# First feed-forward block: six half-width products per weight step become five, with one of 512 columns

### What is the reference?

```python
def _rms(x, g):
    inv = lax.rsqrt(jnp.mean(x * x, axis=-1, keepdims=True) + NORM_EPS)
    return x * inv * g

def _swiglu(x, w_gate, w_up, w_down):
    return (jax.nn.silu(x @ w_gate) * (x @ w_up)) @ w_down

def _layer(h, ...):
    h = h + 0.5 * _swiglu(_rms(h, p['g_ffn1']), p['w_ffn1_gate'], p['w_ffn1_up'], p['w_ffn1_down'])
    mix = _mixer(_rms(h, p['g_mix']), ...)
    h = h + mix
    h = h + 0.5 * _swiglu(_rms(h, p['g_ffn2']), ...)
```

### Which lines change?

In the first feed-forward block the 544 tokens are cut into 288 and 256 instead of twice 272. For the 256 tokens, the high weight meets the high and the low activations in one matmul of 512 columns, which fills a PSUM bank: the low products stand beside the high ones instead of being added to them by TensorE. The matmul of the low weight with the high activations of the 256 adds onto the low half of that bank. A step is then matmuls of 288, 288, 512, 288 and 256 columns, 1632 in all as in six times 272. VectorE takes such a tile out of PSUM with one operation over the 544 columns that lie together and one over the other 256 columns, and adds the two: for gate and up tiles with three operations in place of one, for down tiles with two, the last of them behind a wait for the one before. The other stages keep the old helper.

```diff
+WIDE, NARROW = 288, 256
...
+    x_both = inside("x_both", [2, KC, TOK], FR, rx, 0, RX)
+    x_hi, x_lo = x_both[:, 0, :, :], x_both[:, 1, :, :]
+    hid_both = inside("hid_both", [2, max(BLOCKS), TOK], FR, rh, 0, RH)
+    hid_hi, hid_lo = hid_both[:, 0, :, :], hid_both[:, 1, :, :]
+    low_part = inside("low_part", [2, NARROW], FP, rw, 14720, RW)
...
+    def whole_of(two):
+        return two.rearrange("p b n -> p (b n)")[:, 512 - WIDE:512 + NARROW]
+    def low_of(two):
+        return two.rearrange("p b n -> p (b n)")[:, 512 + NARROW:512 + 2 * NARROW]
...
                         dve.wait_ge(S.tile_done, t + r + 1 + 4 * i)
-                        nc.vector.tensor_tensor(halves(dst), src, halves(rstd[:, :]), ALU.mult).then_inc(S.evac, 1)
+                        nc.vector.tensor_tensor(low_part[:, r % 2, :], low_of(src), rstd[:, WIDE:TOK], ALU.mult)
+                        nc.vector.tensor_tensor(dst, whole_of(src), rstd[:, :], ALU.mult).then_inc(S.part_done, 1)
+                        dve.wait_ge(S.part_done, t + r + 1 + 4 * i)
+                        nc.vector.tensor_tensor(dst[:, WIDE:TOK], dst[:, WIDE:TOK], low_part[:, r % 2, :], ALU.add).then_inc(S.evac, 1)
...
                     dve.wait_ge(S.tile_done, t + m + 1)
-                    nc.vector.scalar_tensor_tensor(out=halves(h[:, m, :]), in0=dtile(t + m), scalar=0.5, in1=halves(h[:, m, :]),
+                    both = d[:, (t + m) % 2, :, :]
+                    nc.vector.scalar_tensor_tensor(out=h[:, m, :], in0=whole_of(both), scalar=0.5, in1=h[:, m, :],
+                                                   op0=ALU.mult, op1=ALU.add).then_inc(S.part_done, 1)
+                    dve.wait_ge(S.part_done, t + m + 1)
+                    nc.vector.scalar_tensor_tensor(out=h[:, m, WIDE:TOK], in0=low_of(both), scalar=0.5, in1=h[:, m, WIDE:TOK],
                                                    op0=ALU.mult, op1=ALU.add).then_inc(S.evac, 1)
...
+        def five(par, pos, nk, xh, xl, both, wait_x=None, value=0, ks=None, out=None):
+            out = d[:, par, :, :] if out is None else out
+            wide, narrow, low = out[:, 0, 512 - WIDE:512], out[:, 1, :], out[:, 1, NARROW:2 * NARROW]
+            for k in range(nk) if ks is None else ks:
+                if wait_x is not None:
+                    pe.wait_ge(wait_x, value + k + 1)
+                hi, lo, first, last = w_hi[:, pos, k, :], w_lo[:, pos, k, :], k == 0, k == nk - 1
+                mm(wide, hi, xh[:, k, 0:WIDE], start=first, stop=False)
+                mm(wide, hi, xl[:, k, 0:WIDE], start=False, stop=False)
+                mm(narrow, hi, both[:, :, k, WIDE:TOK], start=first, stop=False)
+                mm(wide, lo, xh[:, k, 0:WIDE], start=False, stop=last)
+                ins = mm(low, lo, xh[:, k, WIDE:TOK], start=False, stop=last)
+            return ins
...
-                    tile(s, t, 0, 0, KC, x_hi, x_lo, **wx)
+                    tile_five(s, t, 0, KC, x_hi, x_lo, x_both, **wx)
...
-                products(0, 0, 0, nb, hid_hi, hid_lo, ks=[nb - 1], **hid_in).then_inc(S.tile_done, 1)
+                five(0, 0, nb, hid_hi, hid_lo, hid_both, ks=[nb - 1], **hid_in).then_inc(S.tile_done, 1)
```

More of the change, by code:

```diff
@@ L509, in build @@
                  """x_in0 x_in1 x_in2 x_in3 x_in4 gains_in consts_in ones_in raw_first hi_first lo_first root_cell s5_in pt_in ukt_in vw_in h0_in mask_in stores h_out h_in uv2_in
-                 hi_done lo_done tile_done evac sq_done sum_done ss_done rms_done xhi_done x_ready
+                 hi_done lo_done tile_done evac sq_done sum_done ss_done part_done rms_done xhi_done x_ready
                  silu_done hid_done hidh_done hidl_done s5_act s5_dve idx_done
@@ L1475, in gate_up @@
                         dst = (gate, up)[r % 2][:, r // 2, :]
-                        src = e[:, 2:4, 0:HALF] if first and r == 2 else d[:, r % 2, :, 0:HALF]
+                        src = e[:, 2:4, :] if first and r == 2 else d[:, r % 2, :, :]
                         dve.wait_ge(S.tile_done, t + r + 1 + 4 * i)
-                        nc.vector.tensor_tensor(halves(dst), src, halves(rstd[:, :]), ALU.mult).then_inc(S.evac, 1)
+                        nc.vector.tensor_tensor(low_part[:, r % 2, :], low_of(src), rstd[:, WIDE:TOK], ALU.mult)
+                        nc.vector.tensor_tensor(dst, whole_of(src), rstd[:, :], ALU.mult).then_inc(S.part_done, 1)
+                        dve.wait_ge(S.part_done, t + r + 1 + 4 * i)
+                        nc.vector.tensor_tensor(dst[:, WIDE:TOK], dst[:, WIDE:TOK], low_part[:, r % 2, :], ALU.add).then_inc(S.evac, 1)
                 gate_up(0, first=b == 0)
@@ L2158, in _, with products @@
         mm = nc.tensor.matmul
-        def products(par, pos, c0, nk, xh, xl, wait_x=None, value=0, ks=None, out=None):
-            out = d[:, par, :, 0:HALF] if out is None else out
+        def products(par, pos, c0, nk, xh, xl, wait_x=None, value=0, ks=None):
+            out = d[:, par, :, 0:HALF]
             for k in range(nk) if ks is None else ks:
@@ L2176, in tile, with tile_five @@
             products(t % 2, pos, c0, nk, xh, xl, **kw).then_inc(S.tile_done, 1)
+        def tile_five(s, t, pos, nk, xh, xl, both, i_s=0, i_t=0, **kw):
+            pe.wait_ge(S.lo_done, s + 1 + i_s)
+            pe.wait_ge(S.evac, t - 1 + i_t)
+            five(t % 2, pos, nk, xh, xl, both, **kw).then_inc(S.tile_done, 1)
         def column_sums(norm, bank, before=None):
@@ L2299, in ffn @@
                     pe.wait_ge(S.lo_first, 1)
-                    products(0, 0, 0, KC, x_hi, x_lo, ks=range(4), **wx)
+                    five(0, 0, KC, x_hi, x_lo, x_both, ks=range(4), **wx)
                     pe.wait_ge(S.lo_done, 1)
-                    products(0, 0, 0, KC, x_hi, x_lo, ks=range(4, KC), **wx).then_inc(S.tile_done, 1)
+                    five(0, 0, KC, x_hi, x_lo, x_both, ks=range(4, KC), **wx).then_inc(S.tile_done, 1)
                     pe.wait_ge(S.lo_done, 2)
-                    products(1, 1, 0, KC, x_hi, x_lo).then_inc(S.tile_done, 1)
+                    five(1, 1, KC, x_hi, x_lo, x_both).then_inc(S.tile_done, 1)
                     column_sums(norm, 0, before)
                     pe.wait_ge(S.lo_done, 3)
-                    products(0, 0, 0, KC, x_hi, x_lo, out=e[:, 2:4, 0:HALF]).then_inc(S.tile_done, 1)
-                    tile(3, 3, 1, 0, KC, x_hi, x_lo)
-                else:
-                    tile(s, t, 0, 0, KC, x_hi, x_lo, **wx)
-                    tile(s + 1, t + 1, 1, 0, KC, x_hi, x_lo)
+                    five(0, 0, KC, x_hi, x_lo, x_both, out=e[:, 2:4, :]).then_inc(S.tile_done, 1)
+                    tile_five(3, 3, 1, KC, x_hi, x_lo, x_both)
+                else:
+                    tile_five(s, t, 0, KC, x_hi, x_lo, x_both, **wx)
+                    tile_five(s + 1, t + 1, 1, KC, x_hi, x_lo, x_both)
                 with pe.Fori(2 if t == 0 else 1, nb) as i:
                     for r in range(2):
-                        tile(s + r, t + r, r, 0, KC, x_hi, x_lo, i_s=2 * i, i_t=2 * i)
+                        tile_five(s + r, t + r, r, KC, x_hi, x_lo, x_both, i_s=2 * i, i_t=2 * i)
                 s, t, f = s + 2 * nb, t + 2 * nb, f + nb
@@ L2323, in ffn @@
                     pe.wait_ge(S.evac, t + r - 1)
-                    products(r, r, 0, nb, hid_hi, hid_lo, ks=ks, **hid_in)
-                products(0, 0, 0, nb, hid_hi, hid_lo, ks=[nb - 1], **hid_in).then_inc(S.tile_done, 1)
-                products(1, 1, 0, nb, hid_hi, hid_lo, ks=range(nb // 2, nb)).then_inc(S.tile_done, 1)
+                    five(r, r, nb, hid_hi, hid_lo, hid_both, ks=ks, **hid_in)
+                five(0, 0, nb, hid_hi, hid_lo, hid_both, ks=[nb - 1], **hid_in).then_inc(S.tile_done, 1)
+                five(1, 1, nb, hid_hi, hid_lo, hid_both, ks=range(nb // 2, nb)).then_inc(S.tile_done, 1)
                 if b > 0:
@@ L2329, in ffn @@
                         s5_matrices(b, m - 2)
-                        tile(s + m, t + m, m % 2, 0, nb, hid_hi, hid_lo)
+                        tile_five(s + m, t + m, m % 2, nb, hid_hi, hid_lo, hid_both)
                 else:
@@ L2333, in ffn @@
                         for r in range(2):
-                            tile(s + r, t + r, r, 0, nb, hid_hi, hid_lo, i_s=2 * i, i_t=2 * i)
+                            tile_five(s + r, t + r, r, nb, hid_hi, hid_lo, hid_both, i_s=2 * i, i_t=2 * i)
                 s, t = s + KC, t + KC
```

### What did one profiled run look like?

How to read it: one execution, slowest core, us unless ns; L and a number is a source line. 1 busy time by engine, 2 the same in 40 slices (tenths; PEclk the granted TensorE clock), 3 DMA queues, 4 the chain that set the end, 5 groups by cost and what they waited for, 6 DMA issues and landing times.

```text
span 1331.7 us, 28531 instructions
## 1 busy us (share of the span) xinstructions
PE 1285.5 (97%) x11292; PEld 1184.4 (89%) x11292; DVE 786.8 (59%) x1398; ACT 516.0 (39%) x950; POOL 368.2 (28%) x393
## 2 busy tenths in 40 slices
PE   7999999999999999999999998999979999999997
PEld 7999999999999998966777665899979999999997
DVE  6335325333436797634444464554897988977964
ACT  5232221222225212233323344345555465466454
POOL 0218327125523001352222220032222222222202
PEclk9999999999999999999999999999989999999999
DMA  6223222322313321369999999444456686686721
GB/s 246 87 72 110 80 71 68 100 73 77 104 56 127 128 85 45 116 236 316 331 344 337 338 327 340 174 150 122 104 126 144 163 203 142 161 210 139 174 79 68
DMA packets 101993, 212.23 MB, mean 159 GB/s; under 512 B 12785, under 2 KB 26514, under 8 KB 101554
## 3 DMA queue, kind: packets, MB, share of 16 engines
q1 hardware_dynamic: 87586, 184.51, 42.6%
q0 software_dynamic: 11264, 19.41, 8.4%
q10 hardware_dynamic: 3024, 6.69, 1.3%
HBM read 200.87 MB, written 9.69 MB: 158 GB/s over the span
## 4 chain that ended last, share of the span: by engine, by line
PE 77%; DVE 10%; issue 4%; ACT 3%; DMA 3%; POOL 3%; SPq 1%; ACTq 0%; DVEq 0%; POOLq 0%
PE d L2169 37%; PE e L2276 9%; PE d L2276 8%; PE e L2514 7%; DMA kv<-kv_src 2%; PE e L2546 2%; PE e L2565 2%; DVE w_lo L1417 2%; PE d L2578 1%; PE d L2599 1%; PE e L2549 1%; PE d L2189 1%; DVE h_lo L1566 1%; SPq L546 1%; DVE ws_lo L1528 1%
## 5 line engine op out<-in xcount | busy, mean ns | idle before, releaser
L1417 DVE TENSOR_TENSOR w_lo<-raw,w_hi 128x1024 fp32r<-128x1024 f32 (+2 forms) x127 | 151.8, 1195 | 196.9 <-ACT w_hi L772 196.0
L772 ACT CAST w_hi<-raw 128x1024 fp32r<-128x1024 f32 (+2 forms) x127 | 123.6, 973 | 294.3 <-PE d L2169 276.9
L2169 PE MATMUL d<-x_hi,w_hi 128*128 128x272 f32 x976 | 205.0, 291 | 8.7 <-DVE w_lo L1770 6.8
L2169 PE MATMUL d<-x_hi,w_lo 128*128 128x272 f32 x976 | 202.7, 289 | 0.0
L2169 PE MATMUL d<-x_lo,w_hi 128*128 128x272 f32 x976 | 202.1, 289 | 0.0
L1528 DVE TENSOR_TENSOR ws_lo<-wr,ws_hi 128x512 fp32r<-128x512 f32 (+1 forms) x224 | 151.5, 683 | 41.7 <-ACT ws_hi L888 40.8
L2169 PEld LDWEIGHTS d<-x_hi,w_hi 128*128 128x128 f32 x976 | 154.3, 189 | 11.5 <-DVE w_lo L1770 6.8
L888 ACT CAST ws_hi<-wr 128x512 fp32r<-128x512 f32 (+1 forms) x224 | 128.7, 581 | 89.3 <-PE e L2276 42.9
L2169 PEld LDWEIGHTS d<-x_lo,w_hi 128*128 128x128 f32 x976 | 154.3, 190 | 0.0
L2169 PEld LDWEIGHTS d<-x_hi,w_lo 128*128 128x128 f32 x976 | 153.2, 190 | 0.0
L1392 POOL DMA_INDIRECT kr<-kr_src,gidx x64 | 61.2, 957 | 171.6 <-PE e L2549 160.7
(11 more groups left out here) (437 smaller groups left out, 3137.4 us busy)
## 6 DMA issues: line engine op xcount, KB each, us to landing
kv<-kv_src SPq DMA_DIRECT2D x256, 256.0 KB
wr<-w_gu SPq DMA_DIRECT2D x100, 256.0 KB, 3.9
raw<-w_gu SPq DMA_DIRECT2D x47, 512.0 KB, 3.6
raw<-w_post SPq DMA_DIRECT2D x34, 512.0 KB, 4.3
wr<-w_gu POOLq DMA_DIRECT2D x40, 256.0 KB, 5.3
wr<-w_d2b SPq DMA_DIRECT2D x40, 192.0 KB, 2.9
raw<-w_d1b SPq DMA_DIRECT2D x16, 384.0 KB, 3.2
raw<-w_in SPq DMA_DIRECT2D x10, 512.0 KB, 3.6
```

The lines of the kernel that those rows point to most:

```text
L772: nc.scalar.copy(w_hi[:, s % 2, 0:n, :], raw[:, raw_pos(s), 0:n, :]).then_inc(S.hi_done, 1)
L1417: nc.vector.tensor_tensor(w_lo[:, s % 2, 0:n, :], raw[:, raw_pos(s), 0:n, :], w_hi[:, s % 2, 0:n, :].bitcast(FP), ALU.subtract).then_inc(S ...
L2169: ins = mm(out[:, b, :], w[:, pos, c0 + k, :], x[:, k, b * HALF:(b + 1) * HALF], start=first, stop=stop)
```

### How fast was the old version?

| what | value |
|---|---|
| TensorE busy over the span of 1331.7 us | 1285.5 us, 97% |
| profiled execution, first to last instruction (its own time) | 1331.7 us |
| TensorE weight loads busy | 1184.4 us, 89% |
| VectorE busy | 786.8 us, 59% |
| ScalarE busy | 516.0 us, 39% |
| GpSimd busy | 368.2 us, 28% |
| TensorE busy from 250 to 350 us (inside the first feed-forward) | 99.17 us of 100, granted clock 1.00 |
| VectorE busy in the same stretch | 35.14 us of 100 |
| records of L2169 matmuls `d<-hid_hi,w_hi` | 352, of 128x272 |

### What did the forecast say?

TensorE was taken to bound the kernel where the change acts: 6.4 us saved on matmuls, less 3 us at block changes and 1 to 1.5 us elsewhere for VectorE, net about 2 us less: 1332.6 us, range 1322 to 1339.

### What happened to the run time?

Change in run time: +0.42%.

The changed kernel took 1339.61 us (median of 8 runs, 1336.95 to 1344.58), the kernel before 1333.77 us beside it (8 runs). The ratio is 1.0042 with a 95% interval of 1.0025 to 1.0059: slower by about 5.8 us, where 2 us less had been forecast. The profiled execution has a span of 1335.5 us, 3.8 us above that of before.

What follows compares the result with a forecast made beforehand.

Steps and rivals of the forecast that it cites:

- the first term: TensorE's 528 feed-forward steps: dropping one matmul of six saves 12 ns a step, 6.4 us less.
- The second term: VectorE's added operations: hidden within a block, exposed at four block changes, 4 x 0.75 = 3 us, plus 1 to 1.5 us elsewhere.
- The term's other 1 to 1.5 us: Given back at the last down tile before the mixer and where VectorE's queue holds TensorE in blocks two and three.
- The strongest way to the slower side: The 12 ns go with the columns, nothing saved, VectorE's 4.5 us make it 1339 us; slower overall was given 0.19.

### Why was the prediction wrong?

**The step that failed is the first term: 12 ns saved for each matmul dropped.** The forecast took what a matmul of 272 columns needs beyond its columns at 2.4 GHz, 125.4 - 113.3 = 12 ns, for a price per matmul, and reckoned 528 steps x 12 ns = 6.4 us for dropping one matmul of six. Measured, a step took 752 ns with six matmuls of 272 columns, 750 ns with five (288, 288, 512, 288 and 256), and 746 ns when the 512 were cut in two again, always for 1632 columns. So no price of 12 ns per matmul is to be seen; a step takes about 0.46 ns a column, however it is cut. 528 x 2 ns make 1.0 us; the five products alone, without VectorE's added work, measured 1.3 us less than the kernel before, which the interval of 0.9977 to 1.0007 doesn't tell from nothing. What holds the column at 0.46 ns, where the granted clock of 1.00 would give 0.417, these runs do not show.

On the fixed part, the Trainium skill's page "TensorE: Matmul & The Clock Gate", section "Wait — 56ns, not 53.3ns?", gives a warm matmul N / 2.4 GHz + 2.5 ns from start to start, the 2.5 ns for each matmul. By that 272 columns would take 116 ns; here they took 125, and one matmul more a step did not show its 2.5 ns, so for these float32r products with a weight load before each the measurement decides against it.

**The second term was right in kind, and in size at the changes of block.** It said that VectorE's added operations are hidden inside a block and exposed at the four changes from gate and up to down tiles, 0.75 us each. Measured, the way from the last `w_lo` to the first waiting matmul grew from 3.68 to 4.47 us at the fourth block, 0.79 us. With the added work left out of only the last up tile of each block, 4 tiles of 76, the kernel took 1335.96 us, 3.65 us less than the changed kernel. An operation over 256 columns took 0.41 to 0.43 us and not the 0.34 us scaled from 544 columns; but where the next one waited for nothing it started after 0.33 to 0.34 us, so the sum of 0.75 came out nearly right. The Trainium skill's page "VectorE: DVE Perf Modes", section "The TRN2 errata — SBUF-src ops pay a fixed extra latency per instruction", says that VectorE operations with a source in SBUF pay a fixed cost for each instruction. Each of these operations has one, and the line through 0.42 us at 256 and 0.72 us at 544 columns leaves 0.15 us at none, which agrees in kind.

The term's other 1 to 1.5 us were put in the wrong places. They were to come from the last down tile before the mixer and from waits for VectorE's queue in the second and third blocks. The last down tile took 9.22 us to the column sums in both traces (429.60 to 438.82 us, and 425.28 to 434.50 before), and TensorE's four waits for `w_lo` grew from 3.0 to 3.2 us.

**A place was missed: the start.** The forecast looked for VectorE on the path at the block changes and at the end of the feed-forward. But the first gate and the first up tile wait in PSUM for the normalization, and when its reciprocal is done VectorE takes both out in a row while TensorE waits for their banks. That wait grew from 0.8 to 2.4 us. With the added work left out there too, and in the first down tile of each block, the wait was 0.8 us again, and the kernel took 1332.41 us, 0.9984 of before, although 66 of 76 tiles kept the added work.

**The main cause, outright:** the change saves about 1 us of TensorE, since the columns are the price, and adds VectorE work that is exposed in a few places. Four changes of block at 0.8 us, 1.6 us at the start and 0.35 us in the fourth block's down tiles (29.29 us from the end of their wait to the next column sums, 409.53 to 438.82, against 28.94 from 405.56 to 434.50 before) are 5.2 us; less 1.0 us that makes 4.2. In the traces the changed kernel lost 4.9 us between the start of its second tile and its last step in the feed-forward (15.42 to 431.84 us, against 16.04 to 427.54), 0.7 us more than this sum counts. Its profiled execution ended only 3.8 us later, since it had come to the second tile 0.6 us earlier and spent 0.5 us less in the stages behind, which the change doesn't touch. The medians lie 5.8 us apart (3.3 to 7.9 by the interval). Leaving VectorE's added work out brought the time back to 1332.59 us. The strongest way to the slower side that the forecast named, the 12 ns go with the columns and VectorE's work makes it 1339 us, is what happened in kind, at 1339.61 us, and it had been given too small a chance. That the figure came so near is in part luck: 1 to 1.5 of its 4.5 us were not paid where it put them, and the start, which it did not have, took their place.

**What stays open.** The remaining one or two microseconds between medians and traces. The granted clock is a candidate. With the added work left out of the last up tiles alone, it fell to the 1.2 GHz level behind the longer wait at the start in the profiled execution (0.62 on average from 32 to 36 us, 18 matmuls in place of 28). The changed kernel's eight runs had mean granted clocks of 0.988 to 0.993, 0.991 at the median, and the slowest run, 1344.58 us, had the lowest; 35 runs of the kernel before had 0.990 to 0.995, 0.994 at the median. The median was 0.991 as well with the last up tiles alone left out, and 0.994 with the ten tiles or all of the added work left out. But it was 0.994 also with six matmuls, where the wait at the start is as long, so the wait alone does not decide it. How often the clock falls just there, and what that costs on average, was not measured.

### What carries over to other kernels?

Before counting on fewer and longer matmuls, compare starts at two widths in a trace: here 256, 272, 288 and 512 columns all cost 0.45 to 0.46 ns a column, and merging saved next to nothing. (The 512 columns lay in two separate ranges; one unbroken range was not tried.) Work moved to an engine with idle time was free here only in tiles whose consumers don't wait; look for every place where the pipeline is drained (a start behind a reduction, a change of phase), since there the helper's operations lie on the path. Leaving the added work out of a handful of tiles is a cheap way to see where it is paid: here leaving out 10 tiles of 76 brought all of it back.

### What was unexpected of the hardware?

Cutting a matmul of 512 columns over two separate ranges into two of 256 made a step shorter, from 750 to 746 ns over 31 steps; no run shows why. And a wait of 2.3 us of TensorE, after 12 us of nearly unbroken work, was once followed by a drop of the granted clock from 2.4 to 1.2 GHz, which cost as much again as the longer wait itself: the last up tile of the first block came 1.65 us later than in the changed kernel's trace, where a wait of 2.4 us left the clock alone.
